# Retention: a chunk's transposes and state products ahead of the output products of the chunk one lower

### What does this kernel compute?

```python
def step(S, qkv):
    qc, kc, vc = qkv
    scores = jnp.einsum('bhid,bhjd->bhij', qc, kc) * dmask
    o = (jnp.einsum('bhij,bhje->bhie', scores, vc)
         + jnp.einsum('bhid,bhde->bhie', qc * q_dec, S))
    S = S * chunk_dec + jnp.einsum('bhjd,bhje->bhde', kc * k_dec, vc)
    return S, o
...
r = of + flip(ob)
mu = jnp.mean(r, axis=-1, keepdims=True)
rc = r - mu
r = rc * lax.rsqrt(jnp.mean(rc * rc, axis=-1, keepdims=True) + EPS)
r = r.transpose(0, 2, 1, 3).reshape(B, L, RET_V) * g_ret.astype(jnp.float32)
ret_out = (jax.nn.silu(g.astype(jnp.float32)) * r).astype(h.dtype) @ w_ret_br
```

### What does the change do?

On TensorE alone, the transposes (`kq`, called as `kqT`) and the state product (`uf`, called as `outf`) of chunk i-1 are issued right after the query projection of chunk i and ahead of the output products of chunk i-2. The old names `kq` and `uf` no longer mean anything to TensorE; ScalarE, VectorE and GpSimd keep their parts at the old place. No instruction is added or taken away.

```diff
         for i in range(first, last + 4):
             if i <= last:
                 on("q", G, i)
+            if first <= i - 1 <= last:
+                on("kqT", G, i - 1)
+                on("outf", G, i - 1)
             if first <= i - 2 <= last:
                 on("o", G, i - 2)
...
             if first <= i - 1 <= last:
                 on("kq", G, i - 1)
                 on("uf", G, i - 1)
                 on("qd", G, i - 1)
...
-            steps = {... "kq": kq, "uf": uf, "sc": sc, "o": o, ...}
+            steps = {... "kqT": kq, "outf": uf, "sc": sc, "o": o, ...}
```

More of the change, by code:

```diff
@@ L837, in Wo @@
                         mm(ps[:, b + half, :], ypre_[G][:, kk, tok(G, cidx)], w[:, o_:o_ + 512], kk == 0, kk == 7, *names)
-            steps = {"setup": setup, "ada0": ada0, "ada": ada, "T": T, "hid": hid, "seven": seven, "last7": last7, "y": y, "y3": y3, "K": K, "UB": UB, "q": q, "g": g, "kq": kq, "uf": uf, "sc": sc, "o": o, "rgT": rgT, "vs": vs, "u": u, "sp": sp, "gates": gates, "W": Wo}
+            steps = {"setup": setup, "ada0": ada0, "ada": ada, "T": T, "hid": hid, "seven": seven, "last7": last7, "y": y, "y3": y3, "K": K, "UB": UB, "q": q, "g": g, "kqT": kq, "outf": uf, "sc": sc, "o": o, "rgT": rgT, "vs": vs, "u": u, "sp": sp, "gates": gates, "W": Wo}
             def on(name, *args):
```

### Where does the old version spend its time?

How to read it: one execution, slowest core, us unless ns; L and a number is a source line. 1 busy time by engine, 2 the same in 40 slices (tenths; PEclk the granted TensorE clock), 3 DMA queues, 4 the chain that set the end, 5 groups by cost and what they waited for, 6 DMA issues and landing times.

```text
span 1274.1 us, 19048 instructions; the slowest of 8 cores (1265.9 to 1274.1 us)
## 1 busy us (share of the span) xinstructions
PE 1184.8 (93%) x6521; PEld 597.6 (47%) x6521; DVE 690.1 (54%) x1156; ACT 434.0 (34%) x720; POOL 228.6 (18%) x395
## 2 busy tenths in 40 slices
PE   5499999999999989898999997998999999999997
PEld 2244456664444445544444443454444445664443
DVE  3535467773544869847543386456544446772232
ACT  3233145551323436632211254352223314551111
POOL 2310211001113024322110143232112010000000
PEclk9589999999999989999999998999999999999999
DMA  8991699345249570336979469866994392832232
GB/s 146 226 202 33 109 166 204 54 67 158 99 123 190 167 149 34 68 66 118 172 134 157 94 186 174 159 111 119 169 165 128 88 150 50 150 52 75 105 116 100
DMA packets 45060, 160.33 MB, mean 126 GB/s; under 512 B 5811, under 2 KB 6011, under 8 KB 44958
## 3 DMA queue, kind: packets, MB, share of 16 engines
q0 software_dynamic: 27312, 97.66, 46.5%
q1 hardware_dynamic: 15926, 55.16, 14.1%
q10 hardware_dynamic: 1728, 6.29, 1.3%
HBM read 231.51 MB, written 25.24 MB: 202 GB/s over the span
## 4 chain that ended last, share of the span: by engine, by line
PE 81%; DVE 6%; DMA 4%; ACT 3%; issue 2%; POOL 2%; ACTq 0%; DVEq 0%; POOLq 0%; SPq 0%
PE ps L549 80%; DMA sb_U<-x_in 2%; DMA sb_W<-w_all 2%; PE ps L631 1%; DVE sb_Sb L1275 1%; DVE sb_bn L1342 1%; ACT sb_xn L992 1%; DVE sb_bn L1312 1%; POOL sb_rst L1432 0%; ACT sb_xn L1014 0%; DVE sb_t L1128 0%; PE ps L757 0%; ACT sb_U L970 0%; DVE sb_U L1356 0%; ACT sb_U L975 0%
## 5 line engine op out<-in xcount | busy, mean ns | idle before, releaser
L549 PE MATMUL ps<-sb_hT,sb_W 128*128 128x512 bf16 (+1 forms) x2088 | 445.1, 367 | 7.3 <-ACT sb_hT L898 4.5
L549 PEld LDWEIGHTS ps<-sb_hT,sb_W 128*128 128x128 bf16 x2088 | 203.2, 98 | 218.2 <-issue 17.2
L549 PE MATMUL ps<-sb_W,sb_U 128*128 128x512 bf16 (+1 forms) x1312 | 286.7, 380 | 15.5 <-DMA sb_W<-w_all 14.3
L549 PEld LDWEIGHTS ps<-sb_W,sb_U 128*128 128x128 bf16 x1312 | 130.0, 100 | 165.3 <-issue 18.1
L1421 POOL DMA_DIRECT2D sb_W<-w_all x186 | 100.0, 549 | 559.8 <-PE ps L549 542.6
L549 PE MATMUL ps<-sb_W,sb_hT 128*128 128x512 bf16 x768 | 176.3, 386 | 11.6 <-DVE sb_U L1167 4.2
L1153 DVE SCALAR_TENSOR_TENSOR sb_t<-ps,sb_rst,sb_RG 128x1024 f32<-128x1024 f32 x35 | 44.9, 1284 | 144.5 <-POOL sb_rst L1432 143.7
L549 PEld LDWEIGHTS ps<-sb_W,sb_hT 128*128 128x128 bf16 x768 | 74.8, 99 | 101.2 <-issue 19.3
L549 PE MATMUL ps<-sb_U,sb_W 128*128 128x512 bf16 (+1 forms) x484 | 107.1, 368 | 1.0 <-DVE sb_W L1364 1.0
L912 ACT ACTIVATE sb_junk<-ps 128x1024 bf16<-128x1024 f32 x35 | 35.9, 1025 | 194.9 <-PE ps L549 194.9
L1167 DVE TENSOR_TENSOR sb_U<-sb_tmp,ps 128x512 bf16<-128x512 f32 x57 | 39.0, 686 | 96.9 <-PE ps L549 77.7
(11 more groups left out here) (187 smaller groups left out, 1278.8 us busy)
## 6 DMA issues: line engine op xcount, KB each, us to landing
sb_W<-w_all POOLq DMA_DIRECT2D x186, 512.0 KB, 12.8
xs<-sb_xb SPq DMA_DIRECT2D x24, 512.0 KB, 3.3
sb_xb<-xs SPq DMA_DIRECT2D x24, 512.0 KB, 4.3
sb_U<-x_in SPq DMA_DIRECT2D x12, 512.0 KB, 22.9
sb_xb<-x_in SPq DMA_DIRECT2D x12, 512.0 KB, 6.1
y_out<-sb_xb SPq DMA_DIRECT2D x11, 512.0 KB, 2.9
sb_RG<-rows_s SPq DMA_DIRECT2D x7, 512.0 KB, 6.2
st_out<-sb_Sb ACTq DMA_DIRECT2D x6, 512.0 KB, 8.3
```

The costliest lines, as they stand in the source:

```text
L549: ins = pe.matmul(out, lhsT=lhsT, rhs=rhs, start=start, stop=stop, skip_group_check=again)
```

### How long did it take before?

| | |
|---|---|
| time, median of 3 runs | 1275.09 us (1274.46 to 1275.59) |
| profiled execution, its own time | 1275.63 us |
| its span, slowest core | 1274.1 us |
| spans of the 8 cores | 1265.9 to 1274.1 us |
| TensorE matmul busy | 1184.8 us (93%) |
| VectorE busy | 690.1 us (54%) |
| ScalarE busy | 434.0 us (34%) |
| GpSimd busy | 228.6 us (18%) |
| chain that ended last | TensorE 81%, VectorE 6%, DMA 4%, ScalarE 3% |

### What was predicted before the run?

TensorE (8.22 us) and VectorE (8.11 us) were both taken as close to the bound of each 8.60 us first-group chunk. Seven chunks at 0.4 us, less 0.7 us, gave 2.1 us gained: 1273.0 us, between 1271.0 and 1275.4.

### What happened to the run time?

The kernel needs nearly the same time, 0.19% more.

The changed kernel takes 1277.92 us (median of 20 runs) beside 1275.38 us of the kernel before (20 runs); the ratio is 1.0019, with a 95% interval of 1.0012 to 1.0025, about 2.4 us.

The account below looks back on a forecast made before the run.

Parts of the forecast that it names:

- TensorE's wait for the eviction goes: First group's retention: output products cover ScalarE's eviction, so the scores' wait goes, up to 0.38 us a chunk.
- GpSimd's multiply leaves VectorE's small operation alone: First group: GpSimd's decay multiply runs beside the statistics, no longer holding up a four-column operation; VectorE's loop loses some 0.4 us.
- The first statistics come later, once: First chunk: outputs come about 0.9 us later after the queries, delaying its statistics by about 0.7 us once.
- Nothing happens in the second group: Second group's retention: feed-forward products already stand in the eviction's shadow, so no change in time.
- Nothing is added or removed: Retention: twelve output products only move between the transposes and the scores; nothing is added or taken away.
- The sum ended with retention: Whole-kernel estimate: about seven first-group chunks at 0.4 us, 2.8 us, less 0.7 us, gives 2.1 us.
- The rival named: Retention: one loop, GpSimd's hold-up staying; chunks gain nothing or lose 0.1 to 0.3 us; 1276.5 us, no separate chance given.

Follow-up runs that it names:

- The first group alone: New order for chunks 0 to 7 only, chunks 8 to 11 in the old order, against the kernel before: ratio 1.0006 (0.9997 to 1.0015).
- the second alone: New order for chunks 8 to 11 only, chunks 0 to 7 in the old order, against the kernel before: ratio 1.0003 (0.9993 to 1.0012).

### Why was the prediction wrong?

The main cause of the measured 0.19% lies outside retention: in the turn between the two groups, 220 us behind the first group, TensorE does the same work in 37.56 us instead of 35.61 us, mainly because its granted clock falls to the lower level (1.2 GHz) a second time. That is 1.95 us of about 2.4 us: 1.57 us of it went with the second low stretch when five more matmuls stood ahead of the turn, and 0.38 us stayed, with a pause of VectorE that makes TensorE's last transposes there late. Around it, the first group gains 1.05 us, the second loses 0.96 us, and 0.55 us more are lost behind the second group, where the low stretch of the clock takes 6.8 us instead of 3.4 us on every core.

- **TensorE's wait for the eviction goes: right.** It was 3.2 us over seven chunks, and 0.8 us once is left.
- **GpSimd's multiply leaves VectorE's small operation alone: right in kind.** That operation fell from 0.51 to 0.17 us in a settled chunk. The term was taken too large: in two of the eight chunks the hold-up came back at VectorE's decay multiply (1.23 us for 0.42 us; one chunk had it before), and VectorE's loop won 0.28 us a chunk (59.94 less 57.97 us, over seven steps) where 0.4 us was forecast.
- **The first statistics come later, once: right, and larger.** 0.7 us was forecast; from the first transposes to the first statistics it takes 10.02 us instead of 9.08 us, 0.94 us. So the first group gains about 1.05 us, half of the 2.1 us of the sum.
- **Nothing happens in the second group: wrong.** The step said that feed-forward products already cover the eviction. They do, but TensorE waits there for VectorE to multiply such a product, and that stands behind the statistics, which wait for the outputs. Outputs that come later make it later: one wait of TensorE grew from 0.65 to 0.94 us, and all such waits from 4.2 to 4.9 us. With the new order in the second group alone, that group took 1.06 us longer.
- **Nothing is added or removed: wrong for wait instructions.** In the new order VectorE's wait for the outputs covers the one for the state product, and seven wait instructions of VectorE fall away in the first group. That moved a pause in its stream, as told below.
- **The sum ended with retention: this is the step that failed most.** It added up the change's terms in the two groups alone and took for granted that work behind them keeps its speed. It didn't: the turn lost 1.95 us, more than the first group's gain. Around the turn TensorE waits 6.08 us in both kernels, and the clock goes to the lower level; the first group's earlier end moves the turn against the moments at which the clock changes, so the low stretch reaches 4.55 us past the restart instead of 3.44 us. And VectorE pauses 0.46 us at one multiply in the turn, which it doesn't do in the old order; then a second low stretch of 3.4 us follows on all 8 cores.
- **Both are needed, and the new order isn't.** With five more matmuls between the groups the changed kernel lost the second low stretch on all cores, and the turn took 35.99 us although the pause was still there. With eleven more matmuls in the kernel before, the low stretch lay as in the changed kernel on seven cores, without the pause, and the turn took 35.62 us; so it did on two cores with the new order in the second group alone. With the eleven matmuls and VectorE's multiply made 0.9 us longer, the second low stretch came in the old order, on six of eight cores, and the turn took 37.5 to 37.7 us there.
- **The rival named was not the one that came.** It let one loop of rotation, transposes, outputs and statistics eat the gain (1276.5 us). VectorE is indeed the bound of the changed chunk (8.40 us busy of 8.66 us), and that chunk, in which the hold-up came back, gained nothing. But over the eight chunks the first group still gained.

The pause at the multiply was in the three kernels whose VectorE stream is seven wait instructions shorter ahead of that place, and in none of the five others. The traces say why it comes there. Number VectorE's instructions in order, waits included: in the eight traces, on all cores, each of the 408 pauses of 0.37 to 0.45 us between the end of what stands ahead and a computing instruction falls on an instruction whose number is 60 plus a multiple of 128. Without the seven waits the multiply is number 1596, which is 60 plus 12 times 128. With them it is number 1603, and number 1596 is a wait instruction at which no pause shows. Put back into the changed kernel, the seven waits took the pause from the multiply, and number 1724 stood ahead of a state update in the second group, where 0.34 us of idle time appeared. What VectorE does in such a pause stays open, and so does what sets the moments at which the clock changes.

Two places of the Trainium skill bear on this. "SBUF — State Buffer", in "Who interferes with whom", says that the pair of ports which VectorE shares with GpSimd is an exclusive lock, and that a VectorE instruction with two inputs in SBUF contends with a GpSimd instruction that reads SBUF. The trace agrees: VectorE's decay multiply, which has two such inputs, took 1.23 us when it was issued at 492.27 us against a GpSimd multiply begun at 492.18 us. In three other chunks GpSimd's multiply began at most 0.03 us ahead of it or just behind it; there VectorE's took 0.42 us, and GpSimd's 1.31 to 1.34 us instead of 1.04 us. "TensorE: Matmul & The Clock Gate", in "HAM oscillation — how this bites in real kernels", tells that waits between pieces of work let TensorE's clock fall, so that the next piece starts cold. The trace agrees: behind the wait of 6.08 us, 0.50 is granted at 768 to 772 us in both kernels. With the same work in the turn, a shift of about 1 us in its time and of 0.35 us in one wait made 1.95 us.

### What carries over to other kernels?

A gain of a microsecond upstream can be lost where TensorE waits and its clock falls: compare granted clock and the same instructions' durations far behind the edit, on every core, before blaming the edited stage. An edit that leaves all arithmetic in place can still change how many wait instructions an engine has, and with that where its pauses fall. Where VectorE and GpSimd both sit near the bound, a freed hold-up tends to come back at the next pair of operations, so count their sum over several chunks and not one operation. And an engine's order matters to those who stand behind it: outputs moved later delayed statistics, and with them a product that another stage was waiting for.

### What did the runs show that was not expected?

- More work made a kernel's later stretch faster: 1.19 us added between the groups took 1.57 us off the turn (37.56 to 35.99 us).
- Seven waits on semaphores that were long met cost about 1.2 us: the first group took 80.51 us with them and 79.33 us without. VectorE's state update started 0.06 us later in a chunk (0.19 us against 0.13 us behind the start of the operation ahead of it), and its next multiply then came 0.06 us or more behind GpSimd's, and was held up, in five chunks instead of two.
- The halves don't add up. The first group alone was 0.42 us longer by the stretches, the second alone 0.43 us, and both 2.49 us. The rest is the clock behind the second group: there the low stretch took 3.4 us on every core with either half, and 6.8 us with both.
